# Seeds of the output sums, one half-chunk load and one low part moved in a one-core transformer layer

## The diff under test

Seed 1 takes the place of seed 3, and seeds 2 and 3 go behind the first expert's first chunk and its last gather. The first half of the late chunk is issued behind the first half of chunk 12. The low part of the second half piece is made by VectorE, and GpSimd waits for it. Besides, the normed rows are written in the order in which the gather reads them, so that the first gathers read columns side by side and ScalarE's copy of the gathered rows needs no rearranging.

```diff
@@ SyncE
             load_by_parts(10, 1, 1)
-            sp.wait_ge(s["x2_normed"], 2)
-            sp.wait_ge(s["x2_normed_too"], 2)
-            sp.wait_ge(s["sums_begun"], 1)
-            load_half_chunk(LATE_CHUNK, 1, 0)
             for c in range(N_CHUNK_SLOTS, FIRST_CHUNKS):
                 before = c - N_CHUNK_SLOTS
                 if c in HALVED_RETURNS:
                     sp.wait_ge(s["first_half_used"], len(PIECES) + HALVED_RETURNS.index(c) + 1)
                     load_half_chunk(c, c // CHUNKS, 0)
+                if c == N_CHUNK_SLOTS:
+                    sp.wait_ge(s["x2_normed"], 2)
+                    sp.wait_ge(s["x2_normed_too"], 2)
+                    sp.wait_ge(s["sums_begun"], 1)
+                    load_half_chunk(LATE_CHUNK, 1, 0)
                 chunk_was_used(before // CHUNKS, before % CHUNKS)
@@ GpSimd
-            low_part(1)
+            pool.wait_ge(s["low_made"], 2)
@@ ScalarE
-                A.activation(normed[:, t, HALF:D], rows[:, t, HALF:D], ACT.Copy,
+                A.activation(by_group(normed[:, t, HALF:D]), in_order(rows[:, t, HALF:D]), ACT.Copy,
...
-                by_part = gathered.rearrange("s (b i p) -> s b p i", b=W1_CHUNKS // 2, i=W1_SUB)
-                in_rows = ps[:, GATHER_BANK, :].rearrange("s (b p i) -> s b p i", b=W1_CHUNKS // 2, i=W1_SUB)
-                A.activation(by_part, in_rows, ACT.Copy).then_inc(s["gather_copied"], 1)
+                A.activation(gathered, ps[:, GATHER_BANK, :], ACT.Copy).then_inc(s["gather_copied"], 1)
@@ VectorE
+            ve.wait_ge(s["high_made"], 1)
+            ve.wait_ge(s["low_made"], 1)
+            high, low = (pair(1)[:, i].rearrange("p c n -> p (c n)") for i in range(2))
+            V.tensor_tensor(low, raw_half(1), high, ALU.subtract).then_inc(s["low_made"], 1)
             ve.wait_ge(s["wa_in"], 16)
...
-                V.tensor_scalar(normed[:, t, 0:HALF], rows[:, t, 0:HALF], x2_rstd(t), None, ALU.mult).then_inc(
+                V.tensor_scalar(by_group(normed[:, t, 0:HALF]), in_order(rows[:, t, 0:HALF]), x2_rstd(t), None, ALU.mult).then_inc(
@@ TensorE
-                    first = j * HALF + q // W1_SUB * W1_SUB * P + q % W1_SUB
+                    first = j * HALF + q * P
                     last = M.matmul(ps[:, FIRST_GATHER_BANKS[j], q * SLOTS:(q + 1) * SLOTS],
-                                    normed[:, t, first:first + W1_SUB * (P - 1) + 1:W1_SUB], take[:, t, :],
+                                    normed[:, t, first:first + P], take[:, t, :],
...
             first_gather(0, 1)
-            seed(1)
-            seed(2)
             pe.wait_ge(s["mask_made"], 2)
             count("pos1", 0, upper_r, 1, False, False)
             end_group(count("pos1", 1, ones_r, 1, False, True), "pos1")
-            seed(3, "sums_begun")
+            seed(1)
...
                     elif c == 0:
                         first_gather(1, 1).then_inc(s["xeT_filled"], 1)
+                        seed(2)
+                        seed(3, "sums_begun")
                         pe.wait_ge(s["gate_table"], 2)
```

More of the change, by code:

```diff
@@ L341, in split_used, with by_group, in_order @@
                 filled(eng, LAST_USE[PIECES[m // 2]])
+        def by_group(v):
+            return v.rearrange("s (b i p) -> s b p i", b=W1_CHUNKS // 2, i=W1_SUB)
+        def in_order(v):
+            return v.rearrange("s (b p i) -> s b p i", b=W1_CHUNKS // 2, i=W1_SUB)
         def late_slot(n):
```

## The program it belongs to

```python
x = x + (gate_a * y_a + gate_b * y_b) @ w_mix_out[l]
mem_n = _rmsnorm(mem, norm_mem_g[l])
x = x + _cross_attn(_rmsnorm(x, norm_x_g[l]), mem_n, w_xq[l], w_xk[l], w_xv[l], w_xo[l])
x = x + _moe(_rmsnorm(x, norm_ffn_g[l]), w_router[l], b_router[l], w_e1[l], b_e1[l], w_e2[l], b_e2[l])
return _rmsnorm(x, norm_final_g)
...
def expert_block(args):          # for each block of tokens of expert e
    hcat = xblk @ w1[e] + b1[e]
    glu = jnp.minimum(hcat[:, :D_FF_EXPERT], SWIGLU_LIMIT)
    lin = jnp.clip(hcat[:, D_FF_EXPERT:], -SWIGLU_LIMIT, SWIGLU_LIMIT)
    act = (lin + 1.0) * glu * jax.nn.sigmoid(SWIGLU_ALPHA * glu)
    return act @ w2[e] + b2[e]
```

## Baseline

| what | value |
|---|---|
| time, median of 3 runs (lowest to highest) | 1198.56 us (1197.98 to 1199.02) |
| time of the profiled execution | 1197.94 us |
| its span in the profile | 1196.2 us |
| PE busy | 1145.6 us (96%) |
| VectorE, ScalarE, GpSimd busy | 323.3, 268.4, 208.8 us |
| read from HBM | 451.68 MB, 378 GB/s over the span |
| chain that ended last | PE 82%, DVE 6%, DMA 5% |
| granted TensorE clock, mean | 0.998 of full speed |

### Profiler output for the unedited kernel

How to read it: one execution, slowest core, us unless ns; L and a number is a source line. 1 busy time by engine, 2 the same in 40 slices (tenths; PEclk the granted TensorE clock), 3 DMA queues, 4 the chain that set the end, 5 groups by cost and what they waited for, 6 DMA issues and landing times.

```text
span 1196.2 us, 13898 instructions
## 1 busy us (share of the span) xinstructions
PE 1145.6 (96%) x5588; PEld 536.8 (45%) x5588; DVE 323.3 (27%) x661; ACT 268.4 (22%) x375; POOL 208.8 (17%) x68
## 2 busy tenths in 40 slices
PE   8999999999999999999999999999999999999996
PEld 7788898987333333333333333333333333333332
DVE  4762255025222222222222212122222222212222
ACT  6654445452000111110110101010111011010001
POOL 6986898740000000000000000000000000000000
PEclk9999999999999999999999999999999999999999
DMA  9855766749999999999999999999999999999996
GB/s 332 284 171 171 264 246 185 257 176 394 409 429 428 427 427 428 428 428 428 428 428 429 428 429 428 428 429 427 428 430 428 429 429 429 428 428 428 428 428 271
DMA packets 56169, 453.16 MB, mean 379 GB/s; under 512 B 7046, under 2 KB 7628, under 8 KB 30796
## 3 DMA queue, kind: packets, MB, share of 16 engines
q1 hardware_dynamic: 55776, 452.20, 92.0%
q10 hardware_dynamic: 364, 0.54, 0.1%
HBM read 451.68 MB, written 1.05 MB: 378 GB/s over the span
## 4 chain that ended last, share of the span: by engine, by line
PE 82%; DVE 6%; DMA 5%; ACT 2%; issue 2%; SPq 2%; POOL 0%; another core or an unknown queue 0%; DVEq 0%
PE ps L1973 31%; PE ps L2025 18%; PE ps L1507 11%; DMA late<-in_w_e 4%; PE ps L1551 4%; PE ps L1937 3%; PE ps L1869 2%; PE ps L2009 2%; PE ps L1720 2%; PE ps L1815 2%; DVE middle L1405 2%; DVE middle L1414 2%; PE ps L1952 2%; ACT middle L893 2%; DVE middle L1422 2%
## 5 line engine op out<-in xcount | busy, mean ns | idle before, releaser
L1973 PE MATMUL ps<-late,middle 128*64 128x512 f32 x1024 | 227.5, 595 | 6.6 <-DMA late<-in_w_e 6.5
L568 POOL TENSOR_TENSOR pairs<-raw,pairs 128x2048 fp32r<-128x2048 f32 x41 | 193.1, 4725 | 55.7 <-ACT pairs L663 55.6
L612 POOL TENSOR_TENSOR normed<-normed,extra 128x512 f32<-128x512 f32 x1 | 1.3, 1272 | 922.1 <-ACT normed L930 922.1
L1973 PEld LDWEIGHTS ps<-late,middle 128*64 128x64 f32 x1024 | 71.2, 137 | 150.4 <-issue 135.2
L893 ACT ACTIVATE middle<-middle 128x512 f32<-128x512 f32 x32 | 20.2, 631 | 465.6 <-DVE middle L1405 465.6
L1507 PE MATMUL ps<-pairs,hT 128*128 128x512 f32 x480 | 111.0, 391 | 1.3 <-POOL pairs L568 1.3
L1507 PEld LDWEIGHTS ps<-pairs,hT 128*128 128x128 f32 x480 | 89.5, 188 | 20.8 <-POOL pairs L568 2.0
L663 ACT ACTIVATE pairs<-raw 128x2048 fp32r<-128x2048 f32 x41 | 78.5, 1915 | 59.5 <-PE ps L1507 29.3
L1405 DVE TENSOR_SCALAR middle<-ps 128x512 f32<-128x512 f32 x32 | 22.1, 691 | 250.2 <-PE ps L1973 250.2
L1306 DVE TENSOR_TENSOR middle<-ps,g_ffn 128x512 f32<-128x512 f32 x31 | 21.4, 691 | 174.3 <-PE ps L1910 174.3
L1869 PE MATMUL ps<-normed,middle 128*64 128x512 f32 x248 | 65.3, 605 | 0.0
(11 more groups left out here) (250 smaller groups left out, 1119.8 us busy)
## 6 DMA issues: line engine op xcount, KB each, us to landing
late<-in_w_e SPq DMA_DIRECT2D x78, 2048.0 KB, 34.8
raw<-in_w_e SPq DMA_DIRECT2D x30, 2048.0 KB, 34.6
free_slot<-in_w_e SPq DMA_DIRECT2D x15, 2048.0 KB, 33.6
last_slot<-in_w_e SPq DMA_DIRECT2D x15, 2048.0 KB, 33.4
extra<-in_w_e SPq DMA_DIRECT2D x15, 2048.0 KB, 34.8
shared<-in_w_e SPq DMA_DIRECT2D x15, 2048.0 KB, 34.7
after_rows<-in_w_e SPq DMA_DIRECT2D x14, 2048.0 KB, 34.7
raw<-in_w_in SPq DMA_DIRECT2D x18, 1024.0 KB, 6.3
```

The source lines that it names most:

```text
L568: g.tensor_tensor(low, raw_half(m), high, ALU.subtract).then_inc(s["low_made"], 1)
L1973: last = M.matmul(ps[64 * j:64 * j + 64, HIDDEN_BANKS[h], :], xeT[:, c % 2 * W1_SUB + part, j0:j0 + SLOTS], w[:, h * D + j * HALF:h * D + ...
```

## On the chip

New time over old: 1.0017, so close to no change.

| | before | after |
|---|---|---|
| median of 20 runs each | 1198.92 us | 1200.51 us |
| lowest to highest | 1196.67 to 1202.17 | 1198.41 to 1204.88 |
| ratio after / before, 95% interval | | 1.0017 (1.001 to 1.0024) |
| the profiled run / its span | 1197.94 / 1196.2 us | 1201.07 / 1199.3 us |

The kernel became slower by 1.6 us in the medians; the ratio, times 1198.92, is 2.0 us (1.2 to 2.9). The ratio is an estimate of its own over all runs and not the quotient of the two medians, here and in the experiments.

What follows compares the result with a forecast made beforehand. The prediction took the stream of weight loads to bound the end: 1198.6 us plus 1.4 us net from an emptied queue gave 1200.0 us, 8 times in 10 between 1197.8 and 1202.2.

Steps and rivals of the forecast that it cites:

- the end moves with the stream of loads: Last experts: 29.36 us each against 27.67 of PE work; PE time saved after about 285 us only lengthens the wait.
- the early low part: Near 15 us: VectorE's low part frees some 2.3 us of POOL, but the gap ending at 32.13 hangs on ScalarE; counted 0.
- the queue runs empty for about 2 us: Around the first expert: loads issued at 293.5 and 298.0 us leave about 2 us of empty queue, 1.4 us net loss.
- the deeper backlog: At 300 to 305 us, which ran at only 351 GB/s: the backlog makes good part of the 2 us, leaving 1.4.
- 0.5 us of gain for the first expert: End of the routing: two seeds leave PE's path, one of which delayed the counts; the first expert starts 0.5 us earlier.
- The way in which it could have ended faster: Gaps of 1.07 and 0.5 us close, the queue stays full, end 1197.3 us; chance of over 0.2% faster 0.10.

Runs made afterwards that it cites:

- the gap alone: Kernel before with seeds 1 and 2 moved behind the counts, ahead of seed 3, loads as before: 1201.91 us against 1198.65 for before, ratio 1.0015.
- old order of loads: Changed kernel with the late half issued ahead of chunk 12's first half again, behind the late seeds: 1206.38 us against 1198.29 for before, ratio 1.0064.

## Looking back

### Why the prediction was right, and what it lacked

The main cause of the measured outcome, 1200.51 us against 1198.92 (ratio 1.0017), is that the queue of weight loads runs empty around the first expert, and nothing later makes that up: 325 GB/s from 284 to 310 us instead of 390. With TensorE's work left exactly as it was and only the load of half a chunk, with those behind it, held back, so that the queue emptied at the same places as in the change's profiled run, the kernel took 1201.56 us against 1198.65. With the low part by VectorE and the new order of rows alone it took 1198.25 against 1198.29. A fall of TensorE's clock, which delays the same loads further, adds to it in a part of the runs.

- **That the end moves with the stream of loads, so that TensorE's time after 285 us is worth nothing by itself: right.** The late experts take 29.36 us before and 29.37 after, with the same 1.24 us of idle for a load. With seed 1 put back ahead of the wait for the mask, the profiled run started its first expert at 290.94 us, 1.2 us earlier than before, and its span was still 1.7 us longer. TensorE's time there isn't without worth, though: the loads wait for chunks that it has used, so a late TensorE makes them late.
- **That the early low part gives nothing: right.** The kernel with this part and the order of rows alone took the time of before. VectorE makes the low part in 2.29 us, but GpSimd's low part after the next starts at 27.38 us instead of 27.48, because ScalarE still stands for the memory rows until 21.56. TensorE's row that ends the first gap starts at 32.02 instead of 32.13.
- **That the queue runs empty for about 2 us and the net loss is 1.4 us: the total was right for the median, the steps behind it were partly off.** The forecast had loads at 293.5 and 298.0 us. With the clock held (the profiled run with seed 1 moved ahead of the mask) they came at 292.92 and 297.49, and 2.2 us of loads were missing; in the profiled run of the change itself they came at 294.72 and 299.29, with 3.9 us missing and 3.1 us on the span. The forecast counted one empty stretch and 2 us until a load flows. The run shows two, each a little over 1 us long (no bytes move from 294.5 to 295.5 us, nor from 299.25 to 300), and about 1 us until a load flows; but a load alone in the queue moves slowly: the megabyte issued at 294.72 moved at 82 GB/s from 295 to 296 us and at no more than 352 in the three microseconds behind. The 20 runs lie between: the seven with a mean clock of 0.998 or more have a median of 1199.65 us, the eight with 0.996 or less one of 1203.04. That 1200.0 us came so near the median of both kinds together is luck in part, since nothing in the forecast stood for the second kind.
- **That the deeper backlog would make part of it good: little of it.** The forecast took 0.6 us off for this, with the slow stretch from 300 to 305 us as its reason and no row for its size. In that stretch the change moved 342 GB/s, where the kernel before moved 351; from 305 to 310 it was 426 against 408, which is 0.2 us of loads. With the clock held (seed 1 moved ahead of the mask) the stretch from 300 to 305 did run at 421.
- **What was left out is the clock.** The forecast took the seed away from TensorE's path and counted 0.5 us of gain for the first expert. The seed had been what TensorE did while the mask was made: without it TensorE stands for 0.68 us, the granted clock then is 0.50 from about 289 to past 292 us (1.2 of 2.4 GHz), and the first expert starts at 292.74 instead of 292.09, not earlier. Where the clock held, the same order of work started it at 291.15 (the profiled run with the late half behind both halves of chunk 12), so the gain there was 0.9 us. The Trainium skill, in "TensorE: Matmul & The Clock Gate" (Part 1), names these two rates and says that recent activity decides between them. The trace agrees on the rates, with 0.50 and 1.00; what decides between them it leaves open, since the same 0.68 us gap was followed by a fall in one profiled run and by none in another. With the three seeds moved behind the counts, still ahead of the first expert, and the loads as before, the kernel took 1201.91 us against 1198.65 (ratio 1.0015), and 6 of 11 such runs had a mean clock of 0.996 or less against 4 of 21.
- **The way in which it could have ended faster**, gaps closed and a queue that doesn't empty, failed at the queue: 59 GB/s from 294 to 296 us, where the kernel before moved 399.

How the measured 1.6 us divide between the queue that empties by its own order and the clock is not settled: runs of the change with a mean clock of 0.998 or more (1199.65) stand about 1.3 to 1.7 us over such runs of the kernel before taken in other sessions (1197.99 and 1198.37), while its other runs spread to 1204.88. A kernel with the late seeds and truly no gap wasn't run.

### What to carry to other kernels

Where a stream of loads sets the end, count what the queue still holds at the moment when issues stop, and the time until the next issue: in the profiled runs here each microsecond of loads not moved cost 0.8 to 1.2 at the end, though TensorE first waited for a load some 700 us later (1001.01 us in the kernel after). Before moving an "idle filler" off a critical path, see what its engine does in its place; work that costs nothing while another engine makes a mask may be what holds the clock, as the counts suggest (25 of 48 runs of kernels with such a gap had a mean clock of 0.996 or less, 10 of 60 runs of kernels without). And where loads are issued in order by one engine, a late wait holds up all behind it: with the load that waited longest put last, the second empty stretch was gone in the profiled run (369 GB/s from 284 to 310 us instead of 325), though the median of its six runs, half of them at a low clock, was no better.

### What the runs showed of the hardware that was not expected

- A gap of 0.63 to 0.68 us in TensorE, amid short matmuls, was followed by some 3 us at half clock in the profiled runs of the change and of the gap alone, and by none in the profiled run with the late half behind both halves, which had the same 0.68 us gap. With the old order of loads the clock also fell at 280 to 284 us, where TensorE had been busy 1.94 of the 2 us before. The same program gave times from 1198.41 to 1204.88 us, and the mean clock sorts them roughly (medians 1199.65 and 1203.04).
- A megabyte issued into an empty queue landed 4.9 us later (302.29 us, old order of loads) and 5.0 us later (294.72 us, the change), while 1.05 MB take 2.5 us at 428 GB/s. Not all of the other 2.5 us is a fixed cost: from 295 to 300 us the change moved 82, 254, 352, 344 and 16 GB/s in the single microseconds, which together is this one load. It begins to flow about 1 us after its issue, and alone in the queue it reaches 428 in none of them.
- The DMA share is no measure of the rate: in the kernel before, 300 to 305 us shows a share of 1.01 at 351 GB/s, and the late experts the same 1.01 at 428.
